# Expert weights in 16 KB runs and 2 MB units

### What is the reference?

```python
def routed_expert_ffn(h, w_router, b_router, w_e1, b_e1, w_e2, b_e2):
    ...
    logits = (ht @ w_router + b_router).astype(jnp.float32)
    top_vals, top_idx = lax.top_k(logits, TOP_K)
    top_w = jax.nn.softmax(top_vals, axis=-1)
    gate = jnp.einsum("tk,tke->te", top_w, jax.nn.one_hot(top_idx, N_EXPERTS, dtype=jnp.float32))
    ...
        hh = jnp.einsum("td,edf->tef", xc, w_e1) + b_e1      # w_e1[e]: 1024 x 2048, 8 MB
        glu = jnp.minimum(hh[..., 0::2], SWIGLU_LIMIT)
        lin = jnp.clip(hh[..., 1::2], -SWIGLU_LIMIT, SWIGLU_LIMIT)
        act = glu * jax.nn.sigmoid(SWIGLU_ALPHA * glu) * (lin + 1.0)
        act = act * gc[..., None].astype(act.dtype)
        return jnp.einsum("tef,efd->td", act, w_e2) + gc.astype(b_e2.dtype) @ b_e2   # w_e2[e]: 1024 x 1024, 4 MB
```

### What does the change do?

Row r of a weight matrix lay in partition r mod 128 of chunk r // 128. Now each partition takes 2 adjacent rows of w_e1 (8 KB each) and 4 adjacent rows of w_e2 (4 KB each), so a partition reads 16 KB that are contiguous in memory, and one load brings 2 MB: four for w_e1 and two for w_e2 an expert, where there were eight and four of 1 MB. The ring keeps its size. The other operand of the contraction follows: the transposes take every second column of the gathered rows and every eighth of the hidden ones, where it was every column and every second. The last expert's w_e2 units are loaded in halves. The biases b_e1 are turned from 64 partitions in eight transposes instead of four.

```diff
+W1_ROWS, W2_ROWS = 2, 4
+W1_UNITS, W2_UNITS = KC // W1_ROWS, F // P // W2_ROWS
+W1_UNIT, W2_UNIT = 2 * F * W1_ROWS, D * W2_ROWS
...
+    def row_cols(q):
+        a = P * W1_ROWS * (q // W1_ROWS) + q % W1_ROWS
+        return slice(a, a + W1_ROWS * (P - 1) + 1, W1_ROWS)
+
+    def hidden_cols(q, par):
+        a = 2 * (P * W2_ROWS * (q // W2_ROWS) + q % W2_ROWS) + par
+        return slice(a, a + 2 * W2_ROWS * (P - 1) + 1, 2 * W2_ROWS)
...
-                ins = TE.transpose(PS[:, B_GATHER, P * q:P * q + P], xg[:, P * q:P * q + P], ident[:])
+                ins = TE.transpose(PS[:, B_GATHER, P * q:P * q + P], xg[:, row_cols(q)], ident[:])
...
-            pe.wait_ge(S(f"landed{c}"), 16 * (i + 1))
+            u, j = c // W1_ROWS, c % W1_ROWS
+            if j == 0:
+                pe.wait_ge(S(f"landed{u}"), 16 * (i + 1))
...
-            ins.then_inc(S("w1_used"), 1)
+            if j == W1_ROWS - 1:
+                ins.then_inc(S("w1_used"), 1)
...
+            for c in (2 * pair, 2 * pair + 1):
+                k, j = c // W2_ROWS, c % W2_ROWS
+                if j == 0:
+                    pe.wait_ge(S(f"landed{W1_UNITS + k}"), 16 * (i + 1))
+                elif last and j == 2:
+                    pe.wait_ge(S(f"rest_landed{k}"), 16)
...
-                                       Hs[:, 256 * q + par:256 * q + 256:2], ident[:])
+                                       Hs[:, hidden_cols(q, par)], ident[:])
...
-        w1_v = w_e1[0].rearrange("e (c p) n -> e c p n", p=P)
-        w2_v = w_e2[0].rearrange("e (k j p) n -> e k p j n", p=P, j=2)
+        w1_v = w_e1[0].rearrange("e (c p j) n -> e c p (j n)", p=P, j=W1_ROWS)
+        w2_v = w_e2[0].rearrange("e (k p j) n -> e k p (j n)", p=P, j=W2_ROWS)
...
-            load_w2(E - 1, k)
+            sp.dma_start(ring2[:, k, 0:2 * D], w2_v[E - 1, k, :, 0:2 * D]).then_inc(S(f"landed{W1_UNITS + k}"), 16)
+            sp.dma_start(ring2[:, k, 2 * D:], w2_v[E - 1, k, :, 2 * D:]).then_inc(S(f"rest_landed{k}"), 16)
```

More of the change, by code:

```diff
@@ L50 @@
 U_OF = {n: u for u, n in enumerate(UNIT_NAMES)}
-UNIT = 2048
-W1_UNITS, W2_UNITS = KC, F // P // 2
-UNITS = W1_UNITS + W2_UNITS
+W1_ROWS, W2_ROWS = 2, 4
+W1_UNITS, W2_UNITS = KC // W1_ROWS, F // P // W2_ROWS
+W1_UNIT, W2_UNIT = 2 * F * W1_ROWS, D * W2_ROWS
 AT_TURN, AT_SCATTER, AT_GATHER, AT_GATHER_TURN, AT_HIDDEN = 1, (3, 5), 4, 6, 2
@@ L65, in at @@
         return nc.alloc_sbuf_tensor_at(name, shape, dt, offset=base + off)
-    ring = at("ring", [P, UNITS, UNIT], 0)
+    ring1 = at("ring", [P, W1_UNITS, W1_UNIT], 0)
+    ring2 = at("ring_w2", [P, W2_UNITS, W2_UNIT], 65536)
     win = {n: at(f"w_in_{n}", [P, KC, b - a], o) for n, (a, b, o) in CHUNKS.items()}
@@ L75, in build @@
     sq = at("squares", [P, 2304], 87040)
-    R = UNITS * UNIT * 4
+    R = 98304
     X = at("x_sb", [P, NT, D], R)
@@ L127, in build @@
     more_i = at("more_steps", [P, 1], R + 44704, I32)
-    b1s = at("b1_rows", [P, 512], R + 73696)
+    b1s = at("b1_rows", [2 * E, F], R + 73696)
     b2s = at("b2_sb", [E, D], R + 82912)
@@ L482, in _ @@
         pe.wait_ge(S("b1_in"), 16)
-        turn_blocks("b1", [b1s[:, 256 * c + par:256 * c + 256:2] for c in range(2) for par in range(2)])
+        bank = turn.next()
+        turned_no["b1"] = turn.n
+        if turn.n > 4:
+            pe.wait_ge(S("turned_out"), turn.n - 4)
+        for k in range(8):
+            ins = TE.transpose(bank[:, 64 * k:64 * k + 64], b1s[:, hidden_cols(k // 2, k % 2)], ident[0:64, 0:64])
+        ins.then_inc(S("turned"), 1)
         def gather(i):
@@ L542, in multiply_w1, with multiply_w2 @@
                     ins = TE.matmul(PS[SLOTS * h:SLOTS * h + SLOTS, B_W1 + b, :], left,
-                                    ring[:, c, F * h + 512 * b:F * h + 512 * b + 512],
+                                    ring1[:, u, 2 * F * j + F * h + 512 * b:2 * F * j + F * h + 512 * b + 512],
                                     start=(c == 0), stop=(c == KC - 1))
-            ins.then_inc(S("w1_used"), 1)
[L547 to L555, removed]
+            if j == W1_ROWS - 1:
+                ins.then_inc(S("w1_used"), 1)
+        def multiply_w2(i, pair, last=False):
+            for c in (2 * pair, 2 * pair + 1):
[4 more added lines that the diff above has]
+                    pe.wait_ge(S(f"rest_landed{k}"), 16)
+                if c == 0:
+                    pe.wait_ge(S("act_ready"), i + 1)
+                    if not (isinstance(i, int) and i == 0):
+                        pe.wait_ge(S("y_out"), i)
                 for h in range(2):
                     ins = TE.matmul(PS[SLOTS * h:SLOTS * h + SLOTS, B_W2, :], actT[:, c % 4, c // 4, :],
-                                    ring[:, W1_UNITS + k, D * j + 512 * h:D * j + 512 * h + 512],
+                                    ring2[:, k, D * j + 512 * h:D * j + 512 * h + 512],
                                     start=(c == 0), stop=(c == KC - 1))
-            ins.then_inc(S("w2_used"), 1)
+                if j == W2_ROWS - 1:
+                    ins.then_inc(S("w2_used"), 1)
         def turn_hidden(i):
@@ L569, in turn_hidden @@
                     ins = TE.transpose(PS[:, B_HID + par, P * q:P * q + P],
-                                       Hs[:, 256 * q + par:256 * q + 256:2], ident[:])
+                                       Hs[:, hidden_cols(q, par)], ident[:])
             ins.then_inc(S("hidden_turned"), 1)
         def step(i):
-            for c in range(W1_UNITS):
+            for c in range(KC):
                 multiply_w1(i, c)
@@ L584, in step @@
                     turn_gathered(i + 1)
-            for k in range(W2_UNITS):
+            for k in range(KC // 2):
                 multiply_w2(i - 1, k)
@@ L622, in _ @@
         scatter(nn - 2, 0)
-        multiply_w2(nn - 1, 0)
+        multiply_w2(nn - 1, 0, last=True)
         scatter(nn - 2, 1)
-        for k in range(1, W2_UNITS):
-            multiply_w2(nn - 1, k)
+        for k in range(1, KC // 2):
+            multiply_w2(nn - 1, k, last=True)
         turn_hot(nn - 1)
@@ L658, in load_w1 @@
         def load_w1(e, c):
-            sp.dma_start(ring[:, c, :], w1_v[e, c]).then_inc(S(f"landed{c}"), 16)
+            sp.dma_start(ring1[:, c, :], w1_v[e, c]).then_inc(S(f"landed{c}"), 16)
         def load_w2(e, k):
-            sp.dma_start(ring[:, W1_UNITS + k, :].rearrange("p (j n) -> p j n", j=2),
-                         w2_v[e, k]).then_inc(S(f"landed{W1_UNITS + k}"), 16)
-        w1_v = w_e1[0].rearrange("e (c p) n -> e c p n", p=P)
-        w2_v = w_e2[0].rearrange("e (k j p) n -> e k p j n", p=P, j=2)
+            sp.dma_start(ring2[:, k, :], w2_v[e, k]).then_inc(S(f"landed{W1_UNITS + k}"), 16)
+        w1_v = w_e1[0].rearrange("e (c p j) n -> e c p (j n)", p=P, j=W1_ROWS)
+        w2_v = w_e2[0].rearrange("e (k p j) n -> e k p (j n)", p=P, j=W2_ROWS)
         sp.wait_ge(S("mm_done"), made["vc1"])
-        for c in (6, 7):
+        for c in range(6 // W1_ROWS, KC // W1_ROWS):
             load_w1(0, c)
@@ L674, in _ @@
         sp.dma_start(wmo[:], w_mo[0].rearrange("(c p) n -> p c n", p=P)).then_inc(S("w_mo_in"), 16)
-        sp.dma_start(b1s[:], b_e1[0].rearrange("e (q n) -> (e q) n", q=4)).then_inc(S("b1_in"), 16)
+        sp.dma_start(b1s[:], b_e1[0].rearrange("e (h n) -> (e h) n", h=2)).then_inc(S("b1_in"), 16)
         sp.dma_start(b2s[:], b_e2[0]).then_inc(S("b2_in"), 16)
         sp.wait_ge(S("mm_done"), made["mem_v1"])
-        for c in (0, 1):
+        for c in range(2 // W1_ROWS):
             load_w1(0, c)
@@ L684, in _ @@
         sp.wait_ge(S("mm_done"), made["wd11"])
-        for c in range(2, 6):
+        for c in range(2 // W1_ROWS, 6 // W1_ROWS):
             load_w1(0, c)
@@ L949, in _ @@
         groups = ((0, 256), (256, 640), (640, 1024))
-        junk = foxNB[:].rearrange("p h n -> p (h n)")
+        junk = foxNB[:].rearrange("p h n -> p (h n)")[:, 256:]
         act.wait_ge(S("self_done"), 1)
@@ L1007, in _ @@
         leave("gates", rt_gateT[:], None, 256, E)
-        leave("b1", b1T[:].rearrange("p e (q k) -> p k (e q)", q=4), 4, 512)
+        leave("b1", b1T[:].rearrange("p e (h k) -> p k (e h)", h=2), 8, 512)
         def xg_leaves(i):
```

### What did one profiled run look like?

One profiled execution on the slowest core, in us unless ns is written; L12 is line 12 of the kernel. 1 busy time (PEld: TensorE's weight loads), 2 busy tenths in 40 slices (PEclk: granted clock), 3 DMA queues, 4 the chain that ended last, 5 costly groups with the idle time before them and its releaser, 6 DMA issues.

```text
span 1242.4 us, 14484 instructions
## 1 busy us (share of the span) xinstructions
PE 1143.9 (92%) x4988; PEld 453.0 (36%) x4988; DVE 324.0 (26%) x693; ACT 193.4 (16%) x391; POOL 111.0 (9%) x286
## 2 busy tenths in 40 slices
PE   6989988779999999999999999999999999999997
PEld 4656844552333333232222222222222222222222
DVE  4464734440222211112222111111111221111122
ACT  2133332321111111111111111111111111111111
POOL 1020100001011100000000000111000000011000
PEclk9979988767999999999999999999999999999999
DMA  7813416105999999999999999999999999999996
GB/s 251 319 35 136 164 69 238 54 0 205 415 417 417 418 418 418 418 418 418 418 418 418 418 418 418 418 418 418 418 418 418 418 418 417 418 418 417 417 418 279
DMA packets 87843, 430.55 MB, mean 347 GB/s; under 512 B 9328, under 2 KB 16752, under 8 KB 55056
## 3 DMA queue, kind: packets, MB, share of 16 engines
q1 hardware_dynamic: 86832, 427.68, 84.8%
q10 hardware_dynamic: 992, 2.62, 0.6%
HBM read 429.23 MB, written 1.05 MB: 346 GB/s over the span
## 4 chain that ended last, share of the span: by engine, by line
PE 46%; DMA 23%; SPq 22%; DVE 4%; issue 2%; ACT 2%; DVEq 0%; POOL 0%; ACTq 0%; POOLq 0%
DMA ring<-in_w_e_dram 22%; PE banks L542 17%; SPq L662 16%; PE banks L256 11%; SPq L659 6%; PE banks L557 6%; PE banks L519 3%; PE banks L492 3%; PE banks L244 2%; PE banks L291 1%; PE banks L500 1%; DMA w_in_cq<-in_w_in_dram 1%; PE banks L273 1%; PE banks L569 1%; PE banks L272 1%
## 5 line engine op out<-in xcount | busy, mean ns | idle before, releaser
L542 PE MATMUL banks<-ring,xg_T 128*64 128x512 f32 x2048 | 491.1, 604 | 34.1 <-DMA ring<-in_w_e_dram 30.7
L542 PEld LDWEIGHTS banks<-ring,xg_T 128*64 128x64 f32 x2048 | 130.0, 136 | 338.7 <-issue 217.4
L557 PE MATMUL banks<-ring,act_T 128*64 128x512 f32 x1024 | 237.8, 598 | 12.7 <-DMA ring<-in_w_e_dram 12.7
L1460 DVE TENSOR_TENSOR x_sb<-x_sb,banks 128x1024 f32<-128x1024 f32 x64 | 78.1, 1221 | 416.3 <-PE banks L519 399.7
L557 PEld LDWEIGHTS banks<-ring,act_T 128*64 128x64 f32 x1024 | 68.2, 136 | 153.2 <-issue 100.5
L1470 DVE TENSOR_TENSOR glu<-banks,b_T 128x512 f32<-128x512 f32 x32 | 22.1, 691 | 339.3 <-PE banks L569 339.3
L519 PE MATMUL banks<-y_sb,hot_gate_T 64*128 64x512 f32 x256 | 72.0, 640 | 1.8 <-ACT hot_gate_T L1047 1.8
L492 PE MATMUL banks<-h_sb,hot_slot 128*64 128x512 f32 x264 | 64.0, 607 | 2.7 <-POOL hot_slot L796 2.7
L1016 ACT COPY xg_rows<-banks 128x512 f32<-128x512 f32 x33 | 19.3, 585 | 289.9 <-PE banks L492 289.9
L1030 ACT COPY hidden<-banks 128x1024 f32<-128x1024 f32 x32 | 32.4, 1012 | 203.8 <-PE banks L542 203.8
L803 POOL COPY picked<-slot_table 128x2 f32 (+1 forms) x32 | 6.3, 197 | 601.0 <-PE banks L508 601.0
(11 more groups left out here) (257 smaller groups left out, 829.5 us busy)
## 6 DMA issues: line engine op xcount, KB each, us to landing
ring<-in_w_e_dram SPq DMA_DIRECT2D x384, 1024.0 KB, 22.2
w_out_sb<-in_w_out_dram SPq DMA_DIRECT2D x1, 4096.0 KB, 13.3
w_in_qk<-in_w_in_dram SPq DMA_DIRECT2D x1, 2048.0 KB, 14.6
w_mkv_sb<-in_w_mkv_dram SPq DMA_DIRECT2D x1, 2048.0 KB, 10.8
w_in_cq<-in_w_in_dram SPq DMA_DIRECT2D x1, 1536.0 KB, 11.7
w_in_qc<-in_w_in_dram SPq DMA_DIRECT2D x1, 1536.0 KB, 17.1
w_in_kc<-in_w_in_dram SPq DMA_DIRECT2D x1, 1536.0 KB, 15.2
w_in_vc<-in_w_in_dram SPq DMA_DIRECT2D x1, 1536.0 KB, 15.4
```

Source lines behind the costliest of these rows:

```text
L542: ins = TE.matmul(PS[SLOTS * h:SLOTS * h + SLOTS, B_W1 + b, :], left, ring[:, c, F * h + 512 * b:F * h + 512 * b + 512], start=(c == 0), s ...
L557: ins = TE.matmul(PS[SLOTS * h:SLOTS * h + SLOTS, B_W2, :], actT[:, c % 4, c // 4, :], ring[:, W1_UNITS + k, D * j + 512 * h:D * j + 512 * ...
L1460: V.tensor_tensor(X[:, t, :], X[:, t, :], PS[:, first:first + 2, :].rearrange("p b n -> p (b n)"), ALU.add).then_inc(S("added"), 1)
```

### How fast was the old version?

| | before |
|---|---|
| median of 3 runs | 1243.22 us (1242.23 to 1244.12) |
| profiled execution | 1244.21 us |
| its span | 1242.4 us |
| TensorE matmul busy | 1143.9 us (92%) |
| VectorE busy | 324.0 us (26%) |
| ScalarE busy | 193.4 us (16%) |
| GpSimd busy | 111.0 us (9%) |
| moved by DMA | 430.55 MB in 87843 packets |

### Did it help?

Run time went down by 1.5%.

| | before | after |
|---|---|---|
| median of 4 runs each | 1243.67 us (1242.23 to 1244.32) | 1225.52 us (1220.59 to 1226.69) |
| after / before | | 0.9848 (95%: 0.9820 to 0.9877) |
| span of the profiled execution | 1242.4 us | 1224.9 us |
| packets of all DMA | 87843 | 44036 |

The kernel became 18.2 us (1.5%) faster. The page of the kernel after: the DMA lines of its parts 2 and 3, and its costliest DMA issues (count, KB each, us from issue to landing).

The account below looks back on a forecast made before the run. The prediction took the kernel to be bound by the weight stream from about 313 us on, with DMA engines full. It summed 1243.2 - 19 + 2.5 to about 1227 us, 8 in 10 between 1216 and 1239.

Parts of the forecast that it names:

- The stream: From 313 us on, w_e1 going from 618 to 610 us and w_e2 from 316 to 305 us: 19 us less.
- the price of a run: In the weight stream, each contiguous run costs a DMA engine 7.6 ns beyond its bytes, so 16 KB runs reach 426 GB/s.
- TensorE's slack: In the weight stream, TensorE could go a tenth faster than the stream, with slack of nearly 3 us an expert.
- The worry about columns read at stride 8: Transposes of hidden read every eighth column; stride 2 already costs 208 ns a weight load against 141 ns at stride 1.
- The end: Last-but-one expert's w_e2: matmuls wait for both halves of 2 MB, leaving 1.9 us more matmul before the tail; 2 us taken.
- The start: At the start of the stream, the coarser 2 MB units cost under 1 us.
- The strongest way to be slower: In the stream, 16 KB runs go no faster than 4 KB (411 GB/s): w_e1 15 us longer, 1261 us; slower 0.07.

### Why was the prediction right, and by how much its terms were off?

**The main cause.** The weight stream sets the time from 313 us on, and the length of the contiguous run that each DMA packet reads sets its rate. With 16 KB runs it went at 428 GB/s instead of 418, and that is the gain. Run and rate, measured with the load size held or changed:

| run in w_e1 / w_e2 | load | GB/s, 500 to 1200 us | time |
|---|---|---|---|
| 8 KB / 4 KB | 1 MB (kernel before) | 418 | 1243.67 us |
| 8 KB / 4 KB | 2 MB | 418 | 1248.75 us (1.0048 of before) |
| 8 KB / 8 KB | 1 MB | 422 | 1237.13 us (0.9953) |
| 8 KB / 8 KB | 2 MB | 422 | 1236.34 us (0.9947) |
| 16 KB / 16 KB | 1 MB, every second partition | 427 | 1225.93 us (one execution; the kernel before had 1243.36 us on that chip) |
| 16 KB / 16 KB | 2 MB (kernel after) | 428 | 1225.52 us (0.9848) |

The rate follows the run in every line and the load in none. Nor is it how the rows are dealt to the partitions: the third line holds them as the kernel after does, the fourth otherwise, and both have 422. One kernel is not in the table: 16 KB runs in 1 MB loads cut at partition 64 went at 212 GB/s (2140.15 us), and the fifth line shows that the cut does that and not the run or the load. Each run was read as one packet throughout, so these runs do not tell a price of the contiguous read from a price of the packet.

What a run costs comes from the rates. At 422 GB/s one of the 16 engines spends 310.6 ns on 8 KB, and at 428 GB/s 612.5 ns on 16 KB; twice the first less the second is 8.7 ns for each run. An expert's 12 MB now take 768 runs instead of 2048, 80 fewer on each engine, and 80 x 31 experts x 8.7 ns is 21.6 us, which is the gain of the stream below. The prediction took 7.6 ns, from the rates of two short windows (421 and 411) rounded to whole GB/s. The packet records show the same in kind (median of a whole trace, 4 and 8 KB in the kernel before, 16 KB in the kernel after):

```
4 KB   162 ns
8 KB   313 ns     2 x 162 - 313 = 11 ns
16 KB  614 ns     2 x 313 - 614 = 12 ns
```

These differences are more than a run costs in time. The records of an engine overlap, and more with short packets (the DMA share is 1.02 before and 1.01 after); 11.5 ns a run would have made the stream 28.5 us shorter.

**The stream (predicted 19 us less).** The step was that each run has a fixed price, so that 16 KB runs reach 426 GB/s. The mechanism held and the term was undersized, as the price of a run was: the rate is 428 GB/s, and the 382.7 MB left to be moved from 313 us on (31 experts of 12.58 MB, less the 7.4 MB that had come before 313 us) take 894 us where they took 915.5 at 418 GB/s, 21.4 us less.

**TensorE's slack (predicted to be enough).** It was. Its matmuls went from 2928 to 3004 in 700 us, and it still waited 34.8 us there for ring loads. The slack was put at nearly 3 us an expert, from the pace at which TensorE caught up; its idle time was 1.9 us an expert before (43.8 us in 23 experts) and 1.5 us after. The worry about columns read at stride 8 was needless: the weight load of such a transpose took 193 ns, against 208 ns at stride 2 before. The loads that did become slower are those of the gathered rows, which the prediction had no term for: 207 ns at stride 2 against 141 ns at stride 1, four an expert, or 0.3 us of that slack.

**The end (predicted 2 us).** The step was that the last-but-one expert's second half of w_e2 is waited for in one piece, and it was priced as 1.9 us of matmul that stands behind the landing. The wait was as predicted; the price lies ahead of it. From TensorE's last wait for a load to the end are 23.4 us, against 23.7 before, so nothing was added behind it, but that wait is for 1 MB more, 2.4 us of the stream. TensorE's own work sets the tail; DMA engines that stand nearly idle from 1200 to 1203 us (76 GB/s) delay nothing.

**The start (predicted under 1 us).** Here the prediction was off. The load that opens the stream waits for the first unit to be used, and a 2 MB unit is used one chunk later: it was issued at 294.40 us, not 292.38, and 0.3 us of that is time by which TensorE was behind before the first chunk. Up to 313 us the core had moved 264 GB/s x 28 us = 7.4 MB before and 235 x 28 = 6.6 MB after, 0.8 MB or 1.9 us less.

The sum as measured is -21.4 + 1.9 + 2.4 - 0.3 = -17.4 us, against 17.5 us between the two profiled spans and 18.2 us between the medians. Half a GB/s of rounding in a rate is 1 us, so that the last tenths agree by chance. The terms of start and end have a measurement of their own: with 2 MB loads and the old runs the kernel came to its first chunk of w_e1 6.9 us sooner than the kernel before and ended 2.5 us sooner, so it lost 4.4 us at an equal rate of 418 GB/s, where 1.9 + 2.4 are 4.3. The predicted 1227 us came as near as it did partly by luck, because the undersized gain and the undersized start cancelled in part. The strongest way to be slower, that 16 KB runs go no faster than 4 KB ones, was wrong at its first step: longer runs went faster each time, 411, 422 and 428 GB/s at 4, 8 and 16 KB.

Longer runs have little left to give here: 612.5 ns for 16 KB less the 8.7 ns of a run is 603.8 ns, or 434 GB/s with runs that cost nothing, an estimate from the rates above.

The Trainium skill, in "DMA: Bandwidth & Descriptors", section "Where 436 GB/s comes from", puts the ceiling of the 16 ports at 435.2 GB/s. The measured 428 GB/s is 98% of that, an estimate with the figure of the Trainium skill, and no run here went above it.

### What carries over to other kernels?

Where a stretch is bound by DMA that is full at a share of 1, compare the rate of streams that differ in their contiguous run: two rates in one trace (421 and 411 GB/s at 8 and 4 KB) gave the price of a run (7.6 ns, measured since at 8.7), and with it the gain of 16 KB runs to within 2.5 us. Which contraction rows a partition holds is free so long as both operands agree, so long runs can often be had for a strided transpose. Coarser buffer units have their price at the two ends of the stream (4.3 us here, the later start and the later last wait), not in its middle, where 1 MB and 2 MB loads had the same rate: signal their use and their landing in smaller parts there, if the ends matter; that was not tried here beyond the last expert.

### What did the runs show of the hardware?

**Loads to one half of the partitions run at half speed.** With every 2 MB load cut at partition 64, the stream went at 212 GB/s, the 16 KB packets had a median of 1273 ns instead of 614, and the kernel took 2140 us; cut into even and odd partitions it went at 427 GB/s and took 1225.93 us (one execution). The DMA share stood at about 1 in both, so a full DMA share does not mean that bytes move at their full rate. The clock granted to TensorE, which was starved of weights there, averaged 0.82 between 500 and 1200 us, a mixture of its two levels of 1.2 and 2.4 GHz, against 1.00 in the kernel after.

The Trainium skill states in "SBUF — State Buffer", section "Door 1: The DMA port swizzle", that partitions 0 to 63 reach only 8 of the 16 ports that DMA writes through, as bit 6 of the partition number chooses between the two ports of a pair. The trace agrees: loads to one half gave 212 GB/s, half of 428. By the map in that section of the Trainium skill the even partitions reach all 16 ports, and so do the odd ones. With that the trace agrees too, at 427 GB/s.

**SyncE was held up in issuing loads, more before than after.** The issue of a w_e2 load (256 runs of 4 KB) took SyncE a median of 3258 ns in the kernel before, that of a w_e1 load (128 runs of 8 KB) 906 ns, and either kind 333 ns in the kernel after (128 runs of 16 KB). It is not the run length of the load being issued that sets this: with 4 KB runs in 2 MB loads a w_e2 load (512 runs) took 373 ns and a w_e1 load (256 runs of 8 KB) 862 ns. What does was not found. The stream was full in the kernels before and after (DMA share 1.02 and 1.01), so it cost nothing here. The chain of waits of the page before gives SyncE's queue 22% of the span and that of the page after 0%: a share in the chain that carried no time of its own.
